# Input norm of the two-branch layer applied behind its projections, with another order of instructions at six hand-overs

## The diff under test

In the two-branch layer the input is now rounded without its norm factor (`branch_input`), the sums of squares are taken between the products, the first two units of `ab_xb` are multiplied together chunk by chunk, and the factor is multiplied in behind the projections: by VectorE as it evacuates `ab_xb` and `ab_gate`, on the gate rows, on the values and on the output gate. Queries and keys are not multiplied; the logarithm of the factor goes into the gate rows instead. The evacuation of `ab_xb` and `ab_gate` moves from ScalarE to VectorE. Apart from that, the order of instructions is changed at the start (the first unit is loaded and split in two halves), in the splits of the residual inputs, at the columns of the attention layer, behind the single-pass output projections, ahead of the differential attention (its lambda values) and behind its output; the terms of a softplus series are spread over four hand-overs. The diff is cut to its core and goes through the queues of SyncE (`sp`), TensorE (`pe`), ScalarE (`act`) and VectorE (`dve`) in turn.

```diff
+            def load(phase, slot, unit, begin=0, end=None, loaded=None):
+
+                end = phase.tiles if end is None else end
+                sp.dma_start(raw[slot][:, begin:end, :].rearrange("p k f -> p (k f)"),
+                             dram[phase.name][unit, :, begin * P:end * P]).then_inc(loaded or weights_loaded[slot], 16)
+
+            load(phases[0], 0, 0, 0, SUB, consts_loaded)
             sp.dma_start(x[:, 0:X_FIRST, :], dram["x"][:, 0:X_FIRST, :]).then_inc(x_loaded, 16)
...
                 if phase is phases[0]:
+                    sp.wait_ge(consts_loaded, 16)
                     sp.dma_start(ca[:, :], dram["const_a"]).then_inc(consts_loaded, 16)
...
@@ -978,20 +970,34 @@
                 phase = ph["ab_xb"]
+                first = DC * DEPTH * 2
                 pe.wait_ge(prepared, 2)
-                pe.wait_ge(out_evacuated, evacuated(phase, 1 - SLOTS))
+                pe.wait_ge(out_evacuated, evacuated(phase, 2 - SLOTS))
+
+                def add_square(c):
+                    pe.wait_ge(squares_ready, first + c + 1)
+                    nc.tensor.matmul(PS[:, 4, 0:S2], mean, sq[:, c % 4, :], start=(c == 0), stop=(c == DC - 1))\
+                        .then_inc(square_summed, 1)
+
                 for k in range(DC):
                     pe.wait_ge(*ready(k))
                     last = product(PS[0:GATES, 5, 0:S2], gates_hi[:, k, :], gates_lo[:, k, :], src(k), k == 0, k == DC - 1)
                     if k == DC - 1:
                         last.then_inc(ab_sem["gate_sums"], 1)
                     if k % SUB == 0:
-                        pe.wait_ge(split_ready, phase.sub0 + k // SUB + 1)
-                    last = product(PS[:, 0, 0:S2], w_hi[k // SUB][:, k % SUB, :], w_lo[k // SUB][:, k % SUB, :], src(k),
-                                   k == 0, k == DC - 1)
-                    if k % SUB == SUB - 1:
+                        pe.wait_ge(split_ready, phase.sub0 + phase.sps + k // SUB + 1)
+                    for u in range(2):
+                        sub = u * phase.sps + k // SUB
+                        last = product(PS[:, u, 0:S2], w_hi[phase.ring(sub)][:, k % SUB, :], w_lo[phase.ring(sub)][:, k % SUB, :],
+                                       src(k), k == 0, k == DC - 1)
+                    if k == SUB - 1:
                         last.then_inc(sub_multiplied, 1)
-                for u in range(1, phase.body):
+                    if k == DC - 1:
+                        last.then_inc(sub_multiplied, 2 * phase.sps - 1)
+                    if k:
+                        add_square(k - 1)
+                add_square(DC - 1)
+                for u in range(2, phase.body):
                     pe.wait_ge(out_evacuated, evacuated(phase, 1 - SLOTS + u))
                     multiply(phase, 0, u, PS[:, u % SLOTS, 0:S2], src)
                 dense_outputs(phase, src, S2, ready, 1)
...
-            norm_sum(16, S2)
+            keep_busy(12)
...
                 split(phase, 1, 3)
+                if not phase.after.chunkwise:
+                    split(phase.after, 0, 0)
                 unit(1, 0)
                 if phase.after.chunkwise:
                     first_parts(phase.after, 0, 2)
                 unit(1, 1)
                 if phase.after.chunkwise:
                     first_parts(phase.after, 2, 4)
-                else:
-                    split(phase.after, 0, 0)
...
-            def round_normed(number, n):
-
+            def branch_input(phase):
+
+                number = 2 * DEPTH
+                first = DC * number
                 for c in range(DC):
-                    act.wait_ge(xt_ready, c + 1)
-                    nc.scalar.activation(xn_hi[n][:, c, :], xt[:, c % 4, 0:n], ACT.Copy).then_inc(xh_ready, 1)
+                    act.wait_ge(x_ready, first - DC + c + 1)
+                    nc.scalar.activation(xn_hi[S2][:, c, :], h[:, c, :], ACT.Copy, scale=param("norm_mix", c)).then_inc(xh_ready, 1)
+                    act.wait_ge(square_summed, first + c + 1)
+                    nc.scalar.activation(sq[:, c % 4, :], h[:, c, :], ACT.Square).then_inc(squares_ready, 1)
+                split(phase, 0, 2)
+                act.wait_ge(square_summed, FREE_SQUARES + first + DC)
+                rms(S2)
...
                 if k < 0:
+                    act.wait_ge(consts_loaded, 16)
                     for c in range(DC):
+                        if c < 2:
+                            split_part(phase, 0, 0, c)
                         chunk(c)
-                        if c % 2:
+                        if c > 2 and c % 2:
                             split(phase, 0, c // 2)
...
@@ -1835,19 +1841,18 @@
                 A, phase = ab_sem, ph["ab_xb"]
                 for m in range(phase.units):
-                    if m + 1 < phase.units:
-                        split(phase, m // phase.body, m % phase.body + 1)
-                    else:
+                    if 1 <= m < phase.units - 2:
+                        split(phase, 0, m + 2)
+                    elif m == phase.units - 2:
                         split(phase.after, 0, 0)
-                    wait_unit(phase, m // phase.body, m % phase.body)
-                    nc.scalar.activation(lru_xc[:, m, :], PS[:, m % SLOTS, 0:S2], ACT.Identity, bias=param("lru_conv_b", m),
+                    act.wait_ge(out_evacuated, evacuated(phase, m + 1))
+                    nc.scalar.activation(lru_xc[:, m, :], lru_xb[:, m, :], ACT.Identity, bias=param("lru_conv_b", m),
                                          scale=param("lru_conv_w", m * LRU_TAPS + LRU_TAPS - 1)).then_inc(lru_sem["first_tapped"], 1)
-                    nc.scalar.activation(lru_xb[:, m, :], PS[:, m % SLOTS, 0:S2], ACT.Copy).then_inc(out_evacuated, 1)
-                    if m == 0:
+                    if m == 1:
                         act.wait_ge(A["log_in"], 1)
                         step(nc.scalar.activation(r_l, r_e, ACT.Exp))
                         nc.scalar.activation(r_l, r_l, ACT.Ln, bias=one[0:A_HEADS, :]).then_inc(A["log_ready"], 1)
-                    if m == 3:
+                    if m == 4:
                         act.wait_ge(A["floor_in"], 1)
                         nc.scalar.activation(r_en, r_sum, ACT.Exp, scale=-1.0).then_inc(A["floor_ready"], 1)
...
-                    wait_unit(phase, m // phase.body, m % phase.body)
-                    nc.scalar.activation(lru_gate[:, m, :], PS[:, m % SLOTS, 0:S2], ACT.Copy).then_inc(out_evacuated, 1)
                     act.wait_ge(L["gates_summed"], m + 1)
...
                     for st, (_, tl) in enumerate(TILES2):
-                        last = nc.scalar.activation(ab_v[0:tl, st, :], PS[0:tl, 6 + st // 2, (st % 2) * A_DIM:(st % 2 + 1) * A_DIM], ACT.Copy)
+                        last = nc.scalar.activation(ab_v[0:tl, st, :], PS[0:tl, 6 + st // 2, (st % 2) * A_DIM:(st % 2 + 1) * A_DIM], ACT.Copy,
+                                                    scale=ab_rcol[0:tl, st:st + 1])
                     last.then_inc(A["v_ready"], 1)
...
-                    act.wait_ge(out_evacuated, evacuated(phase, (hd + 1) * phase.body))
+                    act.wait_ge(o_factored, hd + 1)
                     nc.scalar.activation(o, o, ACT.Sigmoid).then_inc(A["o_ready"], 1)
...
-                        if n == 0:
-                            if i == 0:
+                        if n == (0 if i else 1):
+                            if i:
+                                output_gate(i - 1)
+                            else:
                                 gelu(DC - 1)
                             if i == 1:
                                 root()
                             exp_tables()
+                            if i == 0:
+                                decay(0)
                         if i:
                             if n == 1:
...
-                        if n == 7 and i + 1 < A_HEADS:
-                            output_gate(i)
...
                 split(phase, 0, 1)
+                act.wait_ge(A["lam_in"], 1)
+                nc.scalar.activation(lam_s[:, 2:4], lam_s[:, 0:2], ACT.Exp).then_inc(A["lam_exp"], 1)
+                split(phase, 0, 2)
                 take(0, 0, proj2[:, 0, META:S2], 0)
-                split(phase, 0, 2)
                 take(0, 1, proj2[:, C_HEADS, :], 1)
+                split(phase, 1, 0)
...
@@ -2133,12 +2144,15 @@
                 after = ph[f"ffn_out{layer}"].after
                 if after.chunkwise:
                     first_parts(after, after.subs - 2, after.subs - 1)
+                else:
+                    split_part(after, 0, 1, 0)
                 post_norm(4 * layer + 3, S1, eps=False)
                 if after.chunkwise:
                     first_parts(after, after.subs - 1, after.subs)
+                else:
+                    split_part(after, 0, 1, 1)
             act.wait_ge(meta_loaded, META_LOADS)
-            norm(16, h, S2)
-            round_normed(2 * DEPTH, S2)
+            branch_input(ph["ab_xb"])
...
```

(152 more changed lines are left out.)

31 lines of the change are left out of this document (13 added, 18 removed).

## The computation

```python
def _rmsnorm_2(x, g):
    y = x * lax.rsqrt(jnp.mean(x * x, axis=-1, keepdims=True) + EPS)
    return y * g

def first_block(x, ...):
    for i in range(DEPTH):                      # DEPTH = 4, x is 256 x 1024
        m = mixer(_rmsnorm(x, norm_w[i, 0]))    # retention, convolution, attention, retention
        x = x + _rmsnorm(m, norm_w[i, 1])
        f = _swiglu(_rmsnorm(x, norm_w[i, 2]), ffn_w_in[i], ffn_w_out[i])
        x = x + _rmsnorm(f, norm_w[i, 3])

def _ab_mixer(hn, w_in, ...):                   # hn = _rmsnorm_2(h, norm_mix[0]), 272 x 1024
    q, k, v, o, gi, gf, xb, gate = _split(hn @ w_in, AB_SPLITS)
    h_a = _mlstm(q, k, v, gi + ifb[:A_HEADS], gf + ifb[A_HEADS:])   # k is scaled by dh ** -0.5
    h_a = rmsnorm_per_head(sigmoid(o) * h_a) * mlstm_norm
    h_b = _rg_lru_branch(xb, gate, ...)         # convolution over 4 taps, gates, scan, * gelu(gate)
    return concatenate([h_a, h_b], axis=-1) @ w_out

def second_block(x, meta_tokens, ...):
    h = concatenate([meta, x], axis=1)
    h = h + _ab_mixer(_rmsnorm_2(h, norm_mix[0]), ...)
    h = h + _sq_relu_mlp(_rmsnorm_2(h, norm_mlp[0]), ...)
    h = h + _diff_attn(_rmsnorm_2(h, norm_mix[1]), ...)
    h = h + _sq_relu_mlp(_rmsnorm_2(h, norm_mlp[1]), ...)
    return _rmsnorm_2(h, norm_final)[:, N_META:]
```

## The kernel as it stood

| | before |
|---|---|
| time, median of 3 runs | 2353.84 us (lowest 2351.47) |
| profiled execution: time, span | 2350.38 us, 2348.4 us |
| TensorE matmul busy | 2309.2 us (98%), 19883 matmuls |
| VectorE busy | 1689.1 us (72%) |
| ScalarE busy | 1343.2 us (57%) |
| GpSimd busy | 71.5 us (3%) |
| read from HBM | 382.93 MB, 164 GB/s over the span |
| granted TensorE clock | 0.999 of full |
| chain of work that ended last | TensorE 83%, VectorE 9%, ScalarE 4%, issue 2%, DMA 1% |

### Its profile

How to read it: one execution, slowest core, us unless ns; L and a number is a source line. 1 busy time by engine, 2 the same in 40 slices (tenths; PEclk the granted TensorE clock), 3 DMA queues, 4 the chain that set the end, 5 groups by cost and what they waited for, 6 DMA issues and landing times.

```text
span 2348.4 us, 55250 instructions
## 1 busy us (share of the span) xinstructions
PE 2309.2 (98%) x19883; PEld 2217.3 (94%) x19883; DVE 1689.1 (72%) x3317; ACT 1343.2 (57%) x2766; POOL 71.5 (3%) x140
## 2 busy tenths in 40 slices
PE   9999999999999999999999999999999999999998
PEld 8899999889998999999998999999898999998998
DVE  7667767977658888776576677658576785677875
ACT  5555556365556556665555565556755554466554
POOL 0000000000001112100000000000000000010000
PEclk9999999999999999999999999999999999999999
DMA  7535665235654455456645446654444555444664
GB/s 246 178 117 170 190 209 174 94 125 162 198 192 136 150 157 158 149 168 196 201 160 178 141 156 188 204 180 147 143 129 130 174 177 179 146 131 142 192 194 145
DMA packets 107520, 387.87 MB, mean 165 GB/s; under 512 B 14432, under 2 KB 16608, under 8 KB 107136
## 3 DMA queue, kind: packets, MB, share of 16 engines
q1 hardware_dynamic: 102656, 380.58, 51.2%
q0 software_dynamic: 4736, 5.58, 0.8%
HBM read 382.93 MB, written 1.05 MB: 164 GB/s over the span
## 4 chain that ended last, share of the span: by engine, by line
PE 83%; DVE 9%; ACT 4%; issue 2%; DMA 1%; POOL 0%; DVEq 0%; ACTq 0%; SPq 0%; POOLq 0%
PE acc L571 24%; PE acc L578 24%; PE acc L577 24%; DVE weights_lo L2178 2%; PE acc L791 1%; PE acc L790 1%; PE acc L789 1%; ACT weights_hi L1336 1%; PE acc L811 1%; DVE h L2337 1%; DVE y L2326 1%; DVE xn_parts L2333 1%; PE acc L724 1%; PE acc L894 1%; PE acc L916 1%
## 5 line engine op out<-in xcount | busy, mean ns | idle before, releaser
L2178 DVE TENSOR_TENSOR weights_lo<-weights,weights_hi 128x512 fp32r<-128x512 f32 (+1 forms) x1160 | 758.6, 680 | 323.6 <-ACT weights_hi L1336 318.9
L1336 ACT ACTIVATE weights_hi<-weights 128x512 fp32r<-128x512 f32 (+1 forms) x1160 | 679.8, 619 | 262.0 <-PE acc L578 233.2
L571 PE MATMUL acc<-xn_parts,weights_hi 128*128 128x256 f32 (+1 forms) x2560 | 726.9, 284 | 9.1 <-DVE weights_lo L2178 6.7
L578 PE MATMUL acc<-xn_parts,weights_lo 128*128 128x256 f32 (+1 forms) x2560 | 716.6, 280 | 0.0
L577 PE MATMUL acc<-xn_parts,weights_hi 128*128 128x256 f32 (+1 forms) x2558 | 716.0, 280 | 0.0
L571 PEld LDWEIGHTS acc<-xn_parts,weights_hi 128*128 128x128 f32 x2560 | 482.0, 188 | 22.9 <-issue 13.2
L571 PE MATMUL acc<-arena_r,weights_hi 128*128 128x256 f32 (+1 forms) x1760 | 494.2, 281 | 3.0 <-DVE weights_lo L2178 1.6
L578 PE MATMUL acc<-arena_r,weights_lo 128*128 128x256 f32 (+1 forms) x1760 | 490.9, 279 | 0.0
L577 PE MATMUL acc<-arena_r,weights_hi 128*128 128x256 f32 (+1 forms) x1754 | 488.8, 279 | 0.0
L578 PEld LDWEIGHTS acc<-xn_parts,weights_lo 128*128 128x128 f32 x2560 | 481.5, 188 | 0.0
L577 PEld LDWEIGHTS acc<-xn_parts,weights_hi 128*128 128x128 f32 x2558 | 481.1, 188 | 0.4
(11 more groups left out here) (341 smaller groups left out, 2302.4 us busy)
## 6 DMA issues: line engine op xcount, KB each, us to landing
weights<-in_ffn_in SPq DMA_DIRECT2D x176, 512.0 KB, 3.9
weights<-in_ffn_out SPq DMA_DIRECT2D x64, 704.0 KB, 4.1
weights<-in_att_in SPq DMA_DIRECT2D x72, 512.0 KB, 3.6
weights<-in_mlp_in SPq DMA_DIRECT2D x64, 512.0 KB, 3.6
weights<-in_mlp_out SPq DMA_DIRECT2D x64, 512.0 KB, 3.6
weights<-in_ret_qk SPq DMA_DIRECT2D x32, 512.0 KB, 4.0
weights<-in_ret_v SPq DMA_DIRECT2D x32, 512.0 KB, 3.9
weights<-in_ret_g SPq DMA_DIRECT2D x32, 512.0 KB, 3.5
```

The lines of the kernel that those rows point to most:

```text
L571: nc.tensor.matmul(acc, hi, src_hi, start=first, stop=False)
L578: return nc.tensor.matmul(acc, lo, src_hi, start=False, stop=last)
L1336: nc.scalar.activation(w_hi[phase.ring(sub)][:, 0:n, :], raw[slot][:, j * SUB:j * SUB + n, :], ACT.Copy)\
L2178: nc.vector.tensor_tensor(w_lo[phase.ring(sub)][:, 0:n, :], raw[slot][:, j * SUB:j * SUB + n, :], w_hi[phase.ring(sub)][:, 0:n, :].bitcast ...
```

## On the chip

The edit hardly moved the run time (+0.25%).

| | before | after |
|---|---|---|
| time, median | 2353.84 us (lowest 2351.47) | 2358.59 us (2356.05 to 2364.38) |
| ratio to before, 95% interval | | 1.0025 [1.0018, 1.0033] |
| profiled execution: time, span | 2350.38 us, 2348.4 us | 2358.11 us, 2356.3 us |
| TensorE matmul busy | 2309.2 us, 19883 matmuls | 2313.3 us, 19874 matmuls |
| VectorE busy | 1689.1 us | 1697.7 us |

The kernel became slower by about a quarter of a per cent. 2345 us was predicted, with 2334 to 2355 as the range. Each kernel ran 13 times; one run of the kernel before took 7783.56 us and is not in the ratio.

The account below looks back on a forecast made before the run. TensorE, busy 2309.2 of 2348.4 us, sets the end, so only idle time and hand-over matmuls can be won. Norm part near zero, hand-overs 9 us: 2353.84 - 9 = 2345 us, range 2334 to 2355.

Parts of the forecast that it names:

- the norm part: Two-branch layer: the earlier start, less the sums of squares and VectorE's new waits, ends near zero.
- The earlier start: Hand-over to the two-branch layer: only the post norm stands ahead, an estimated 3.2 us, so the first product starts 8.3 us earlier.
- The sums of squares: Two-branch layer: eight sums of about 0.46 us each now stand between the products, giving back 3.7 us.
- VectorE's queue: Two-branch projections: VectorE gets 9.1 us more work, some 26 us against TensorE's 18 us; new waits of 4 to 5 us.
- The order at the hand-overs: The hand-overs with changed instruction order: shorter waits and smaller gains at three places win 9 us in all.
- waits for weight remainders: TensorE's waits for weight remainders, 8.3 us in all before: 3 us of them to be won.
- input remainders: TensorE's waits for input remainders, 4.8 us before: 2.5 us of them to be won.
- The start: Start of the kernel: about 1.5 us to be won.
- The attention columns and the last layer: Hand-overs at the attention columns and at the last layer: 1 us to be won at each.
- The other side: Strongest way to a slower kernel: VectorE falls behind through both projections, every split late, 12 us more lost, 2357 us.

## Afterwards

### Why the prediction was wrong

The main cause: the norm part makes the kernel slower, because in the two projections of the two-branch layer (`ab_xb`, `ab_gate`) splitting the weights no longer keeps ahead of TensorE. By the traces this is so because VectorE now takes the results out of the accumulators, and ScalarE and the next split wait for it. With the norm part alone the kernel took 2357.39 us, 1.0019 [1.0009, 1.0028] of the time before; with the new order alone 1.0006 [0.9997, 1.0015]; with both 1.0025 [1.0018, 1.0033]. The prediction had the norm part end near zero and the order win 9 us. Both terms failed: of the 13.6 us between 2345 and 2358.59 us about 9 belong to the order and about 4.6 to the norm part.

**The earlier start: right, a little smaller.** The prediction counted on 8.3 us, with the first product 3.2 us behind the sum of squares that ends the layer before. It stands 5.53 us behind it, and 6.5 us were won. The twelve filler matmuls between them, 24 passes in the timeline, end later than the first input is ready: with seven of them the distance was 3.94 us, which is the estimate but for 0.7 us.

**The sums of squares: right.** The eight that moved between the products were to cost 0.46 us each, 3.7 us in all. From chunk to chunk it is now 1.57 us, of which nine products at 0.124 us are 1.12 us, so a sum costs 0.45 us. Up to the third unit 2.9 us are lost; the wait of 0.57 us that stood ahead of that unit before is in this difference.

**VectorE's queue: the first step that failed.** The prediction saw the late splits and VectorE's new work (9.1 us forecast, 8.1 us more busy time measured from the third unit to the last gate matmul), but put the price at 4 to 5 us. It was 9.3 us: the same stretch took 57.86 us instead of 48.60. Of these, 6.0 us are waits and 1.6 us a stretch at half clock. Part of the other 1.7 us is the same waits counted from start to start (the first three are 0.15 to 0.17 us longer so) and a pause of 0.29 us at 1614.80 for which no wait is listed; the remainder is not put down to lines.

The sum behind the 4 to 5 us, 26 us of VectorE's work against 18 us of products, covers the six units of `ab_xb`. Up to the first gate matmul, one unit behind them, 4.9 us were lost, about what it named (25.71 us instead of 20.80). From there to the last gate matmul another 4.4 us went (32.15 instead of 27.80), with the wait of 2.23 us and the half clock, and the prediction's sum has no term for that second projection. It also set VectorE's work against idle time, and none of that was used: in these windows VectorE idled 12.8 us before and 13.9 us after, so the 8.1 us came on top.

The traces show the chain between the queues that takes the place of two sums. Before, ScalarE took each result from the accumulator itself, so its next split was released by TensorE. These are its groups in 1603:1629 us before:

```profile
L1336 ACT ACTIVATE weights_hi<-weights 128x512 fp32r<-128x512 f32 x18 | 10.3, 623 | 0.0
L1843 ACT ACTIVATE y<-acc,params 128x272 f32<-128x272 f32 x7 | 4.0, 576 | 6.8 <-PE acc L578 6.8
```

and after, where the same step waits for VectorE's evacuation, with the split behind it:

```profile
L1343 ACT ACTIVATE weights_hi<-weights 128x512 fp32r<-128x512 f32 x12 | 6.8, 615 | 0.0
L1849 ACT ACTIVATE y<-arena,params 128x272 f32<-128x272 f32 x8 | 4.9, 616 | 10.8 <-DVE arena L3041 10.8
```

In the same 26 us ScalarE rounded 18 halves of units before and 12 after, though it was idle longer. Each turn now goes from VectorE's evacuation to ScalarE's first tap and split, and back to VectorE for the remainder. What stands in either queue ahead of a split, here gate rows, convolutions, a logarithm or the load of a function table, can then delay the next product. At the border of the two projections, in the wait of 2.23 us, both queues are late. VectorE worked without a pause up to the split that ended this wait, and two convolutions (six operations) stood in its queue ahead of that split:

```profile
1627.76 3.04 DVE L3029 SCALAR_TENSOR_TENSOR y<-arena,params,y 128x271 f32<-128x271 f32 x6
1630.72 1.29 DVE L2190 TENSOR_TENSOR weights_lo<-weights,weights_hi 128x512 fp32r<-128x512 f32 x2
```

ScalarE had its half of the split ready only some 0.3 us earlier, by an estimate from the rows below, for it loads a function table there. The load took 1.28 us in both kernels. Before, it began at 1623.45 us, 1.9 us ahead of the unit's gate matmul (1625.33), and hid behind the products. After, it began at 1628.51, 0.3 us behind that matmul (1628.24):

```profile
1627.87 0.61 ACT L1849 ACTIVATE y<-arena,params 128x272 f32<-128x272 f32 x1 [1.22 <-DVE arena L3041]
1628.51 1.28 ACT L1866 ACT_TABLE_LOAD   x1
1629.80 1.15 ACT L1343 ACTIVATE weights_hi<-weights 128x512 fp32r<-128x512 f32 x2
```

The Trainium skill, "ScalarE: Activation LUTs", "What ACT_TABLE_LOAD costs", gives about 1283 ns for such a load, and the trace agrees (1283 ns). The Trainium skill adds there a drain of about 1.38 us to each switch, which this trace doesn't show: the split began 0.01 us after the load ended.

That it is the work in these queues, and no single item, is what the same stretch in two more profiles points to. With two of the three further taps of the convolution left out, the wait at that border fell from 2.23 to 0.80 us, now ended by ScalarE behind the load (VectorE idled 1.80 us ahead of that split), the half clock went, and the stretch from the sum to the last gate matmul was 4.0 us shorter (the whole kernel, 2357.11 us, not clear of noise). With the gate rows and the logarithm only moved to later units, two waits of 1.87 and 0.99 us shrank to 0.21 and 0.52, but a new one of 1.88 us came where the rows went; the stretch was 0.9 us longer and the kernel no faster (1.0031 [1.0018, 1.0043] of the time before). So the order of the queue alone is not the fault. What wasn't tried is to leave the evacuation with ScalarE, with the factor behind it, or to multiply the first two units one after the other again; that the moved evacuation is what makes the chain late is therefore read from the traces and not shown by a run of its own.

**The order at the hand-overs, the second step that failed: 9 us expected, none shown.** With the new order alone, of the waits for weight remainders 2.3 us went, where 3 were expected. Of those for input remainders none of the expected 2.5 us went: they are 4.8 us, as before. The start gave none of its 1.5 us; the first layer's sum comes at 214.52 us instead of 214.03. The attention columns and the last layer, expected to give 1 us each, gave nothing either: the stretch of the attention layer grew from 290.86 to 292.58 us, and the wait for the last layer's first scores from 0.8 to 2.1 us. How much the attention layer lost is not certain: the five profiles with this order there have 291.4 to 295.6 us, those of the two kernels with the old order there 290.9 and 291.5.

These edits put the split of a weight earlier by putting the rotation or the output of the first head later. In the attention layer the scores wait for that: with the two edits undone its wait of 2.5 us went, and two of 0.80 and 0.93 us ahead of it came back. For the last layer this is not shown, since its wait only fell from 2.1 to 1.6 us. With the two edits undone the kernel took 0.9998 [0.9989, 1.0007] of the time before, so the other edits together win nothing that can be measured in the whole time. In the profiles one stretch did become shorter, in all six with the new order against the two without: the MLP behind the two-branch layer takes 101.5 us instead of 102.7. The differential attention behind it then takes 216.0 to 218.7 us instead of 214.7 and 215.3, and the gain is gone. The fault of the prediction was to add up waits as if each were time won.

**The other side.** The way to 2357 us that the prediction named, VectorE behind through both projections and 12 us more lost than counted, is near to what happened in time (2358.59 us). That is partly luck, for in its parts it is different: 5.6 us were lost from the sum to the last gate matmul where the prediction counted on none, and the 9 us from the order were missing.

### What to carry to other kernels

When an evacuation moves from one engine to another, follow who releases the next weight split, not only whether the new engine has idle time: VectorE idled 13.9 us ahead of its splits and TensorE still waited for it. A wait in the list is not time that an edit there wins: what moves one instruction forward moves another back in the same queue, so ask who waits for that one. At a hand-over, size the fillers by when the first input is really ready (seven instead of twelve made the stretch 1.1 us shorter here).

### What the runs showed of the hardware

TensorE's granted clock fell to half for some 3 us at or shortly after a wait of 1.6 to 2.2 us, once of 3.5 us, in several places that ran at full clock before. Matmuls of 128x272 then start 0.227 us apart instead of 0.124 us, and one unit of 24 products takes about 1.6 us more (4.60 us instead of 3.04). So a wait can cost more than its own length: here 2.23 us of wait and 1.56 us of slow products behind it. It doesn't come behind each such wait. With both parts the wait of 2.71 us for the attention layer's first scores is followed by none (granted clock 1.00 in 740:760 us). And the wait of 1.87 us at 1611 us is followed by a fall with the norm part alone, and by none with both parts, as the two windows 1600:1620 us show, first with the norm part alone, then with both:

```profile
1600.00:1620.00 20.00, 17.59 (x123) 16.87 (x122) 13.20 (x28) 9.12 (x17) 0.00 (x0) 0.91 0.53 184
```

```profile
1600.00:1620.00 20.00, 16.48 (x123) 15.38 (x122) 13.42 (x28) 9.29 (x18) 0.00 (x0) 1.00 0.53 183
```

The Trainium skill, "TensorE: Matmul & The Clock Gate", "What's actually happening", states that the clock is gated by how busy the array has recently been, between 1.2 and 2.4 GHz. The trace agrees with the two levels: 272 columns take 0.227 us at 1.2 GHz, as measured, and 0.113 us at 2.4 GHz, where 0.124 us were measured.
